# Expert weights in units of two k-tiles by 1024 columns, two chunks to a step, narrow halves joined by shift products

**Trace summary.** The page is one execution under the profiler, slowest core; times in us unless marked ns, Lnnn a source line. Parts: engine busy times, 40 slices in busy tenths (PEclk is TensorE's granted clock), DMA queues, the critical chain, the costliest instruction groups (busy, mean ns, idle before and its releaser), DMA issues.

```text
span 1416.2 us, 18413 instructions
## 1 busy us (share of the span) xinstructions
PE 1355.2 (96%) x7105; PEld 1143.3 (81%) x7105; DVE 1249.1 (88%) x1090; ACT 940.2 (66%) x883; POOL 140.5 (10%) x135
## 2 busy tenths in 40 slices
PE   4999899999999899999999999999999999999995
PEld 4868799998977778888888888888888888888884
DVE  6898888885858589999998999999999999999997
ACT  5365443332546467877886887887778787788783
POOL 4099100000057000000000000000000000000000
PEclk9999999998999999999999999999999999999998
DMA  9960899995562089999999999999999999999991
GB/s 357 374 247 30 302 337 324 329 309 199 186 224 90 1 308 396 396 399 399 401 392 396 398 397 396 396 401 387 390 396 397 400 402 388 380 399 400 397 404 68
DMA packets 189587, 467.17 MB, mean 330 GB/s; under 512 B 8734, under 2 KB 10940, under 8 KB 175164
## 3 DMA queue, kind: packets, MB, share of 16 engines
q1 hardware_dynamic: 189008, 465.90, 87.7%
q10 hardware_dynamic: 492, 0.08, 0.0%
HBM read 464.90 MB, written 1.05 MB: 329 GB/s over the span
## 4 chain that ended last, share of the span: by engine, by line
PE 85%; DVE 7%; DMA 4%; ACT 3%; issue 1%; DVEq 0%; SPq 0%; ACTq 0%
PE bank L1736 17%; PE bank L1738 17%; PE bank L1737 17%; PE bank L2203 7%; PE bank L2204 7%; PE bank L2246 3%; PE bank L2248 3%; PE bank L2222 3%; PE bank L1762 1%; PE bank L2149 1%; DMA raw<-in_w_ex_down 1%; DMA raw<-in_w_ex_gate 1%; DVE w_lo L1399 1%; DMA raw<-in_w_ex_up 1%; PE bank L2212 1%
## 5 line engine op out<-in xcount | busy, mean ns | idle before, releaser
L1399 DVE TENSOR_TENSOR w_lo<-raw,w_hi 128x2048 fp32r<-128x2048 f32 x202 | 455.0, 2286 | 26.7 <-ACT w_hi L654 26.3
L654 ACT ACTIVATE w_hi<-raw 128x2048 fp32r<-128x2048 f32 x202 | 381.6, 1916 | 47.7 <-PE bank L1738 19.4
L630 ACT ACTIVATE w_hi<-raw 128x2048 fp32r<-128x2048 f32 (+1 forms) x54 | 102.2, 1894 | 120.1 <-PE bank L1738 103.2
L1399 DVE TENSOR_TENSOR fifth_lo<-raw,fifth_hi 128x2048 fp32r<-128x2048 f32 x67 | 153.2, 2287 | 11.9 <-ACT fifth_hi L654 11.6
L1399 DVE TENSOR_TENSOR more_lo<-raw,more_hi 128x2048 fp32r<-128x2048 f32 x67 | 153.2, 2286 | 11.4 <-ACT more_hi L654 10.8
L1051 DVE TENSOR_TENSOR w_lo<-raw,w_hi 128x2048 fp32r<-128x2048 f32 (+1 forms) x54 | 123.6, 2294 | 24.9 <-ACT w_hi L630 24.7
L654 ACT ACTIVATE fifth_hi<-raw 128x2048 fp32r<-128x2048 f32 x67 | 128.3, 1916 | 16.8 <-DMA raw<-in_w_ex_up 6.0
L654 ACT ACTIVATE more_hi<-raw 128x2048 fp32r<-128x2048 f32 x67 | 128.4, 1916 | 15.9 <-DMA raw<-in_w_ex_up 5.5
L1736 PE MATMUL bank<-h_hi,w_hi 128*128 128x256 f32 x448 | 128.7, 287 | 0.8 <-DVE gate_m L1110 0.8
L1737 PE MATMUL bank<-h_lo,w_hi 128*128 128x256 f32 x448 | 127.1, 284 | 0.0
L1738 PE MATMUL bank<-h_hi,w_lo 128*128 128x256 f32 x448 | 127.1, 284 | 0.0
(11 more groups left out here) (371 smaller groups left out, 2976.2 us busy)
## 6 DMA issues: line engine op xcount, KB each, us to landing
raw<-in_w_ex_gate SPq DMA_DIRECT2D x112, 1024.0 KB, 11.2
raw<-in_w_ex_up SPq DMA_DIRECT2D x112, 1024.0 KB, 11.5
raw<-in_w_ex_down SPq DMA_DIRECT2D x112, 1024.0 KB, 12.2
raw<-in_w_ada SPq DMA_DIRECT2D x48, 1024.0 KB, 6.7
raw<-in_w_in SPq DMA_DIRECT2D x12, 1024.0 KB, 9.3
raw<-in_w_ff_gate SPq DMA_DIRECT2D x10, 1024.0 KB, 6.6
raw<-in_w_ff_up SPq DMA_DIRECT2D x10, 1024.0 KB, 6.3
raw<-in_w_ff_down SPq DMA_DIRECT2D x10, 1024.0 KB, 6.0
```

Of the source, the lines that this page charges most:

```text
L630: act_e.activation(w_hi[:, s % SPLIT, 0:words], raw[:, n % RAW, 0:words], ACT.Copy).then_inc(hi_done, 1)
L654: act_e.activation(dst, raw[:, (N0 + n) % RAW, :], ACT.Copy).then_inc(hi_done, 1)
L1399: dve.tensor_tensor(lo, raw[:, (N0 + n) % RAW, :], hi.bitcast(F32), ALU.subtract).then_inc(lo_done, 1)
```

**Old kernel.**

| | us |
|---|---|
| median of three runs | 1418.75 (1417.06 to 1418.88) |
| profiled execution's own time | 1418.03 |
| its span | 1416.2 |
| PE busy | 1355.2 (96%) |
| DVE busy | 1249.1 (88%) |
| ACT busy | 940.2 (66%) |
| HBM read | 464.90 MB, 329 GB/s over the span |

**Reference program.**

```python
logits = (t @ w_router + b_router).astype(jnp.float32)
top_vals, top_idx = lax.top_k(logits, TOP_K)
top_w = jax.nn.softmax(top_vals, axis=-1)
combine = jnp.sum(jax.nn.one_hot(top_idx, N_EXPERTS) * top_w[..., None], axis=1)
for e in range(N_EXPERTS):
    out = out + combine[:, e:e + 1] * swiglu(t, w_gate[e], w_up[e], w_down[e])
```

**Modification.** The list of units is written anew (`body_of`). A pair is four steps of two chunks, the last of one. A gate or up unit of the first three steps is two k-tiles by 1024 columns, so its rows are 4 KB; those of the last chunk stay as they were. In a step come the L gate and L up units, the S down units of the step before, the S gate and S up units and the L down units of this step. Gate of two chunks goes to banks 0 and 1, up to banks 2 and 3, first for the wide expert, then for the narrow one. The last two S down units of a pair go into the next pair's first step.

The narrow expert's lower half isn't folded any more. ScalarE copies the whole bank to an fp32r tile (`g_low`, `u_low`), and one matmul per bank with a matrix that shifts rows 64 to 127 to rows 0 to 63 adds it to the bank it came from (`add_gate`, `add_up`). Silu and product then run on 128x512 as for the wide expert, `turn_s` transposes the upper 64 rows, and `high_s` and `low_s` split them.

Besides: the rows of a pair are multiplied by the gate and added to x at once (`add_row`), instead of being summed in `acc`; wide and narrow rows are weighted at different places; `final_gain` is loaded at the end; the first slices of the split operand in the attention and dense parts are made one k-tile at a time; and one rounding of ScalarE in layer 0 moves behind the norm.

```diff
-    pair_order = []
-    for c in range(EC):
-        for who in "LS":
-            pair_order += [(who, kind, c, half) for kind in ("gate", "up") for half in range(2)]
-            if c > 0:
-                pair_order += [(who, "down", c - 1, half) for half in range(2)]
-    pair_order += [(who, "down", EC - 1, half) for who in "LS" for half in range(2)]
-    PU = len(pair_order)
-    pair_at = {u: j for j, u in enumerate(pair_order)}
     LAST = EC - 1
+    TOGETHER = [tuple(range(c, min(c + 2, EC))) for c in range(0, EC, 2)]
+    FINAL = len(TOGETHER) - 1
+    def body_of(p):
+        o = []
+        for s, cs in enumerate(TOGETHER):
+            n = 2 * len(cs)
+            o += [(p, "L", kind, s, i) for kind in ("gate", "up") for i in range(n)]
+            if s > 0:
+                o += [(p, "S", "down", s - 1, i) for i in range(2 * len(TOGETHER[s - 1]))]
+            elif p > 0:
+                o += [(p - 1, "S", "down", FINAL, i) for i in range(2)]
+            o += [(p, "S", kind, s, i) for kind in ("gate", "up") for i in range(n)]
+            o += [(p, "L", "down", s, i) for i in range(n)]
+        return o
+    body = [body_of(p) for p in range(PAIRS)]
+    last_downs = [(PAIRS - 1, "S", "down", FINAL, i) for i in range(2)]
...
-        fold = sb("fold", [P, HALF])
+        shift = sb("shift", [P, P], F32R)
...
+            def load_wide_unit(n, kind, s, i, e):
+                slot = n % RAW
+                w = w_ex_gate if kind == "gate" else w_ex_up
+                src = w[0, bass.ds(e, 1), i * 256:(i + 1) * 256, s * 1024:(s + 1) * 1024].rearrange(
+                    "o (k p) n -> p (o k) n", p=P)
+                sp.dma_start(raw[:, slot, :].rearrange("p (k n) -> p k n", k=2), src).then_inc(unit_in[slot], 16)
...
+            sp.wait_ge(up_added, PAIRS * EC)
+            sp.dma_start(final_gain[:, :], g_final.rearrange("(o d) -> o d", o=1).to_broadcast([P, D])).then_inc(final_in, 16)
...
+            def pair_hi_of(n):
+                hi_of(n, pair_hi[n % PAIR_SPLIT], 16 * ((N0 + n) // RAW + 1), S0 + max(n - PAIR_SPLIT + 1, 0))
...
+            def high_s(p, s):
+                m = len(TOGETHER[s])
+                act_e.wait_ge(f_tp, p * len(TOGETHER) + s + 1)
+                act_e.activation(f_pack[:, 0:4 * m, 0:HALF], bank[2][:, 0:4 * m * HALF].rearrange("p (k t) -> p k t", t=HALF),
+                                 ACT.Copy).then_inc(fhi_done, 1)
+                for u in body[p]:
+                    q, who, kind, s, i = u
+                    if number[u] >= 4:
+                        pair_hi_of(number[u])
+                    mine, m = q == p, len(TOGETHER[s])
+                    key = (who, kind)
+                    if mine and key == ("L", "up") and i == 2 * m - 1 and s < FINAL:
+                        for a in range(m):
+                            silu_l(s, a)
...
+                    if mine and key == ("S", "gate") and s < FINAL and i >= 2:
+                        if (p, s) != (0, 0):
+                            high_l(s, i - 2)
+                        elif i == 3:
+                            high_l(s, 0)
+                            high_l(s, 1)
...
+                    if mine and key == ("S", "up") and i >= 2:
+                        keep_gate(s, i - 2)
...
+                    if mine and key == ("L", "down") and s < FINAL:
+                        if i == 2:
+                            keep_up(s, 0)
+                            keep_up(s, 1)
+                        if i == 3:
+                            silu_s(s, 0)
+                            silu_s(s, 1)
...
+                    if mine and key == ("L", "gate") and i == 3:
+                        if s > 0:
+                            high_s(p, s - 1)
+                        elif p > 0:
+                            high_s(p - 1, FINAL)
+                    if mine and u[1:] == ("L", "up", FINAL, 1):
+                        high_s(p, FINAL - 1)
+                    if u == (p, "L", "up", 0, 0) and p > 0:
+                        wide_rows(p - 1)
+                    if u == (p, "S", "gate", 0, 2) and p > 0:
+                        narrow_rows(p - 1)
...
+                    if j == 0:
+                        for k in range(2):
+                            dve.wait_ge(hf_done, 8 * m + k + 1)
+                            dve.tensor_copy(h_hi[:, k, :], src[:, k, :]).then_inc(h_done, 1)
+                            dve.wait_ge(h_done, 10 * m + 2 * k + 1)
+                            dve.tensor_tensor(h_lo[:, k, :], src[:, k, :], h_hi[:, k, :].bitcast(F32),
+                                              ALU.subtract).then_inc(h_done, 1)
+                        continue
...
+            def add_row(n, i):
+                g, half = i // 2, i % 2
+                cs = slice(half * 512, (half + 1) * 512)
+                dve.wait_ge(sc_ready, n * 4 + 4)
+                dve.tensor_tensor(gated_row[:, i % 2, :], bank[4 + i][:, :], gate_f[:, cs], ALU.mult).then_inc(acc_done, 1)
+                dve.wait_ge(acc_done, n * 4 + i + 1)
+                dve.tensor_tensor(x[:, g, cs], x[:, g, cs], gated_row[:, i % 2, :], ALU.add).then_inc(row_added, 1)
+            def low_s(p, s):
+                m = len(TOGETHER[s])
+                dve.wait_ge(fhi_done, p * len(TOGETHER) + s + 1)
+                dve.tensor_tensor(f_pack[:, 0:4 * m, HALF:P], bank[2][:, 0:4 * m * HALF].rearrange("p (k t) -> p k t", t=HALF),
+                                  f_pack[:, 0:4 * m, 0:HALF].bitcast(F32), ALU.subtract).then_inc(flo_done, 1)
+            def gated_s(p, s):
+                for a, c in enumerate(TOGETHER[s]):
+                    dve.wait_ge(fsilu, p * EC + (c + 1))
+                    dve.wait_ge(up_added, p * EC + (c + 1))
+                    dve.tensor_tensor(in_blocks(e_act[:, a, :]), in_blocks(e_act[:, a, :]), by_row_pairs(bank[2 + a][:, :]),
+                                      ALU.mult).then_inc(fact_done, 1)
+                for u in body[p]:
+                    q, who, kind, s, i = u
+                    if number[u] >= 2:
+                        pair_lo_of(number[u])
+                    mine, m = q == p, len(TOGETHER[s])
+                    key = (who, kind)
+                    if mine and key == ("S", "down") and s + 1 < FINAL and i >= 2:
+                        gated_l(s + 1, i - 2)
+                    if mine and u[1:] == ("S", "down", FINAL - 1, 2):
+                        gated_l(FINAL, 0)
+                    if u == (p - 1, "S", "down", FINAL, 1):
+                        gated_l(0, 0)
+                    if u == (p, "S", "gate", 0, 0):
+                        gated_l(0, 1 if p > 0 else 0)
+                    if u == (0, "S", "gate", 0, 1):
+                        gated_l(0, 1)
+                    if mine and key == ("S", "gate") and s < FINAL and i >= 2:
+                        if (p, s) != (0, 0):
+                            low_l(s, i - 2)
+                        elif i == 3:
+                            low_l(s, 0)
+                            low_l(s, 1)
...
+                    if mine and key == ("L", "gate") and i == 1:
+                        if s > 0:
+                            gated_s(p, s - 1)
+                        elif p > 0:
+                            gated_s(p - 1, FINAL)
+                    if mine and key == ("L", "gate") and i == 3:
+                        if s > 0:
+                            low_s(p, s - 1)
+                        elif p > 0:
+                            low_s(p - 1, FINAL)
+                    if mine and u[1:] == ("L", "up", FINAL, 1):
+                        low_s(p, FINAL - 1)
+                    if u == (p, "L", "up", 0, 0) and p > 0:
+                        wide_low_rows(p - 1)
+                    if u == (p, "S", "gate", 0, 2) and p > 0:
+                        narrow_low_rows(p - 1)
+                    if mine and s == 0 and p > 0 and (key, i) in ((("S", "up"), 2), (("S", "up"), 3)):
+                        add_row(p - 1, i - 2)
+                    if mine and s == 0 and p > 0 and (key, i) in ((("L", "down"), 0), (("L", "down"), 1)):
+                        add_row(p - 1, 2 + i)
...
+                def add_gate(s):
+                    for a, c in enumerate(TOGETHER[s]):
+                        pe.wait_ge(gate_kept, p * EC + (c + 1))
+                        mm(bank[a][:, :], shift[:, :], g_low[:, a, :], start=False, stop=True,
+                           skip_group_check=True).then_inc(gate_added, 1)
...
+                def turn_s(q, s):
+                    for a, c in enumerate(TOGETHER[s]):
+                        pe.wait_ge(fact_done, q * EC + (c + 1))
+                    for a, c in enumerate(TOGETHER[s]):
+                        for t in range(4):
+                            o = (4 * a + t) * HALF
+                            last = pe.transpose(bank[2][:, o:o + HALF], e_act[0:HALF, a, t * P:(t + 1) * P],
+                                                ident[0:HALF, 0:HALF])
+                    last.then_inc(f_tp, 1)
```

(81 more changed lines are left out.)

495 lines of the change are left out of this document (210 added, 285 removed).

**Outcome.** Slower: a run takes 1.2% more time than it did.

| | median of runs, us | range, us | ratio to before (95% interval) |
|---|---|---|---|
| before | 1418.82 | 1417.06 to 1423.06 | |
| changed | 1438.26 | 1436.90 to 1438.98 | 1.0121 (1.0103 to 1.0138) |

The changed kernel is 1.2% slower, 19.4 us by the medians; 1440 was predicted. The profiled execution has a span of 1437.0 us against 1416.2, which is 20.8 more.

The account below looks back on a forecast made before the run. TensorE, without a gap in a pair, bound the kernel before; afterwards a loop through TensorE, ScalarE and VectorE would. Experts +23.2 and end -1.4 make +21.8 on 1418.03: 1440 us, range 1395 to 1450, the forecast's own 1430 to 1448.

Parts of the forecast that it names:

- the loop over three engines: Two-chunk step: TensorE to `turn_s` 18.8 us, ScalarE 2.5, VectorE without a gap 39.8, 0.2 to TensorE's start; 61.3 together.
- TensorE's work, 23.0 less: Expert stage: 28 folds go (48.4 us), shift products (13.1) and narrow transposes (12.3) come; gain 23 to 29, 23 taken.
- Full step, 62.0 and 61.3: Steps 1 and 2 of a pair: 62.0 us with the next pair's selection, 61.3 without it in the last pair.
- the gaps between narrow up units: Sign expected on TensorE in each step: gaps of 0.3 us between narrow up units, ended by VectorE's split.
- Step 0, 64.2: First step of a pair: L down 0 at 49.55 us, L down 2 at 56.75, 64.2 in all; TensorE's own 59.4.
- `add_row`'s share: Step 0, VectorE: four operations at 0.7 us, 2.8 before L down 0; two more with splits before L down 2.
- Last step: Step of 14 units and one chunk, whose gathers give VectorE time: 41.1 us, or 36.3 in the last pair.
- first pair: First pair of experts: step 0 of 59.8 us with 5 us of stalls, the whole pair 224.9 us.
- DMA hidden: Expert weight loads: 4 KB pieces at 2.59 us a unit, 61.7 us a step, just under 62.0; faster landing hidden.
- Rival C: Weight loads: 4 KB pieces bring nothing, transfers need 63.6 us a step, 13 us slower, 1453 us; chance 0.10.
- The end, -1.4: Kernel end: from the last narrow down units to the scatter 6.3 us instead of 7.7, as wide rows are weighted earlier.
- Rival A (1395): Expert stage: TensorE stays the only bound as VectorE enters each S run 5.5 us ahead; 1395 us, chance 0.23.

Follow-up runs that it names:

- e10: e7 with e8's edit, and in the first pair both products of gate and up behind the split of S gate 1: 1404.56 us, 0.9895 of before.
- e4: Changed kernel with VectorE splitting only half of each narrow up unit in steps of two chunks, half that low part left out: 1414.36 us, 0.9948 of before.
- e1: Changed kernel with `high_s` and `low_s` one unit later, behind L up 0: 1431.02 us, 1.0075 of before.
- e3: Changed kernel with `high_s` and `low_s` one unit later and the product of gate and up (`gated_l`) of steps 1 and 2 one unit later: 1428.85 us, 1.0054.
- e9: Changed kernel with only the `add_row` additions to x put off from step 0 to step 1: 1432.09 us, 1.0092 of before.
- e5: Changed kernel with wide-expert gate and up units loaded in 2 KB instead of 4 KB pieces, output not the reference's: 1436.62 us, 1.0116 of before.
- e7: e3 with, in steps 1 and 2, two L down units between S gate and S up, and `add_row` additions put off to step 1: 1414.89 us, 0.9985.
- e8: Changed kernel with VectorE's and ScalarE's work around step 0's narrow gate run reordered in pairs 1 to 3: 1438.34 us, 1.0140 of before.
- b1: Kernel before with gate and up units loaded in 4 KB instead of 2 KB pieces, output not the reference's: 1420.07 us, 0.9990 of before.

**Why the prediction was right.**

The mechanism came out: TensorE's work shrank as reckoned, and the loop over three engines, which the order of `high_s` closes, costs more than that. Its time is 1.7 us off, and most of its terms are within a microsecond. That the total is so close is in part luck. From the first product to the last narrow down 909.4 us were reckoned and 906.6 measured: four pairs came out 3.5 us shorter than their sum, and the wait before the last narrow down 3.5 us instead of 2.8. The end gave nothing back where 1.4 was forecast, and what follows the scatter is 0.3 longer. So +20.8 stands against +21.8, with errors of both signs. Term by term:

- **TensorE's work, 23.0 less.** In e10 a pair has nearly no gap and takes 219.24 against 223.70, 4.5 less. Late starts still cost it some 1.8 us; without them the gain is 6.3 a pair, 25 in four, an estimate that lies inside the 23 to 29. The transposes I had priced too high: eight take 0.66 in the chain, 0.88 was taken. e4's step 1 at 58.8 agrees with 58.7.
- **Full step, 62.0 and 61.3.** Measured 61.66 with the selection and 61.06 in the last pair without it. The loop of three engines and its order of parts stand in the chain above; e1, e3 and e4 each loosened one of its parts and shortened it. The signs came out in kind and not all in size: the gaps between narrow up units are 0.2 to 0.9 us instead of 0.3, L down 0 itself is only 0.24 late, and ScalarE's copy to `f_pack` waits 5.1 and 7.0 us for the transposes, not 2.
- **Step 0, 64.2.** Measured 64.1 and 64.5. L down 0 starts 49.7 us and L down 2 56.6 us after the step's first product (49.55 and 56.75 reckoned). The place of one loss was not named: the stall of 2.37 us at S gate 3. `add_row`'s share was priced at 4 x 0.7 before L down 0 and the rest of it later; e9 gives 2.2 to 2.6 us a step back for all four additions. Last step 40.6 (41.1), pair 228.0 to 228.4 (229.3), first pair 224.0 (224.9).
- **DMA hidden.** Right, with more room than claimed. A unit in 4 KB pieces lands every 2.56 us (2.59 estimated). Rival C would have been hidden too: e5 is rival C, and the time doesn't move. It was given 0.10 for 13 us because I compared transfers with the step and not with the pair and its slots. The room isn't endless: in e4, with steps of 60 us, a landing is what makes L down 0 late.
- **The end, -1.4: failed.** It was "6.3 instead of 7.7"; it was 7.85. The last 16 products took 5.4 us instead of 3.7: behind the wait for transposes, copy and low half, TensorE ran at half its rate for some 3 us. I had counted the wait at its own length only. At the full clock it would have been about 6.2 (7.85 less 1.64 for the 15 intervals), or up to 0.4 more if the low half of the last unit, which is ready at 1414.74, had then held a product up; this is an estimate that no run shows.
- **Rival A (1395)** needed a lead that this order doesn't allow. With the order of e10 the kernel comes to 1404.6, so the rival's mechanism exists; what separates 1404.6 from 1395 is mainly the 1.3 us a pair above 217.9 (223.7 less a quarter of 23), a stall of 1.4 us left in the first pair, and the end.

By the Trainium skill ("Perfetto Trace Analysis", Identifying the Most-Contended Engine) the engine of highest occupancy is optimized first, but TensorE's headroom is to be judged by the share of its peak rate or by the busy share of its weight loads, and not by that of its matmuls. Before the change the weight loads were at 81%, the matmuls at 96% and VectorE at 88%, so with the caveat VectorE is the fuller of the two. The change relieved TensorE and lost 1.2%, because the order that fed it was made worse; e4, which relieved VectorE, was 1.7% faster than the changed kernel.

**What to carry to other kernels.**

Work taken off a full engine is worth something only if the engines that feed it keep their lead: for each run of units on which the feeder is slower, compare what it loses over the run with the lead that the waits in its own queue leave it. When steps are merged into longer ones, those runs double and the lead doesn't. Then look for the places where the feeder idles, and put its odd jobs there; the changed kernel went from 1.2% slower to 1.05% faster by order alone.

**What the runs showed of the hardware.**

TensorE's granted clock can drop behind short idle times. The windows of the changed kernel: the 25 us before a stall of 2.37 us, the 3.5 us from that stall's start, and, elsewhere, the last 16 products, behind 2.08 us of idle time.

```profile
965.00:990.50 25.50, 25.50 (x115) 20.62 (x114) 24.24 (x16) 21.32 (x18) 0.00 (x0) 1.00 0.95 348
990.50:994.00 3.50, 1.53 (x5) 0.94 (x5) 3.50 (x4) 3.50 (x3) 0.00 (x0) 0.90 1.01 420
...
1412.28:1417.50 5.22, 5.22 (x16) 4.02 (x16) 3.61 (x3) 1.30 (x3) 0.00 (x0) 0.67 0.01 3
```

At full clock (2.4 GHz) products follow at 0.233 us, in the slow stretches at 0.43 (1413.88 to 1414.31 above), which is the lower level, 1.2 GHz. The same stall in e7 was followed by some eight such starts in one pair (step 0 63.4) and by none in the next (61.9), so the price of a stall of 2.4 us varied between nothing and 1.55 us. In the changed kernel the drop explains the two lengths of step 0: 64.45 with it and 64.08 without, only 0.4 apart, since behind the drop TensorE no longer has to wait at L down 0, where without it 1.22 us are lost (1.45 from start to start, above). The nine kept traces that have this stall have it 27 times; the half clock follows it 11 times. What decides, these runs don't show. At the end of the kernel, behind idle times of 0.85 and 2.08 us with four transposes between them, it followed in the changed kernel and in all ten of its variants. In e3, e4 and e8 it lasted for twelve starts instead of six to eight, and from the last narrow down to the scatter it was 8.9 us instead of 7.8 to 8.0.

Landing of one 1 MB unit within the expert stage took 2.71 us in 2 KB pieces, 2.56 in 4 KB and 2.49 in 8 KB. And b1, with half as many pieces for two thirds of the units, was no faster (0.999, 0.9979 to 1.0002): where the order binds, a shorter transfer shows only as a shorter flight (8.0 us instead of 11.2 from issue to landing for gate).
